# Expert rows taken from unscaled, centred activations, modulated after the gather, and two more slots for expert weights

### Which function is being tuned?

```python
x = layer_norm_2(DEEPNORM_ALPHA * x + (1.0 + gt1) * y, ln1_g[l], ln1_b[l])
h = x * (1.0 + sc2) + sh2
y = hierarchical_moe(h, router_w_group[l], router_b_group[l], router_w_expert[l],
                     router_b_expert[l], moe_w_gate[l], moe_w_up[l], moe_w_down[l])
x = layer_norm_2(DEEPNORM_ALPHA * x + (1.0 + gt2) * y, ln2_g[l], ln2_b[l])

def block_ffn(args):          # in hierarchical_moe, for the rows of one expert
    xb_i, e = args
    return (jax.nn.silu(xb_i @ w_gate[e]) * (xb_i @ w_up[e])) @ w_down[e]
```

### What does the change do?

- The rows are turned straight from the centred tiles of `x`, as soon as these exist. The root r is turned into a column (`root_col`) and applied per token by ScalarE as it evicts the rows from PSUM. `moe_h` and its eight ScalarE operations are gone.
- in_gain and in_shift are applied after the gather, when a pair's rows have been turned back: each of the two copies (ScalarE and VectorE, 128x512) becomes four operations of 128x128 with a scale and a shift per partition.
- GpSimd's multiplication of the eight tiles by r, now needed only for the residual, moves behind the first three gathers. ScalarE's ln1 gain and bias on them move into the first eight pairs, and turning x back moves from the pairs 1 to 8 to the pairs 4 to 11.
- Where `moe_h` lay there are two more slots for the first round of weights, 17 in all. Their loads wait for the last product of the projection. Afterwards 15 slots are used as before.

```diff
+EARLY_SLOTS = MOE_SLOTS + 2
...
+    def place_of(n, b0):
+        if b0 == 0 and n < EARLY_SLOTS:
+            return n
+        return (n - (EARLY_SLOTS if b0 == 0 else 0)) % MOE_SLOTS
+
+    def load_before(n, b0):
+        return n - (EARLY_SLOTS if b0 == 0 and n < EARLY_SLOTS + MOE_SLOTS else MOE_SLOTS)
+
+    def moe_tile(n, b0):
+        i = place_of(n, b0)
+        if i >= MOE_SLOTS:
+            return moe_arena[:, (i - MOE_SLOTS) * SLOT:(i - MOE_SLOTS + 1) * SLOT]
         return moe_ring[:, i, :] if i < MAIN_SLOTS else ring[:, i - MAIN_SLOTS, :]
...
     def blocks_sync(e, S, b0, b1, first=0, limit=None):
...
-                if n >= MOE_SLOTS:
-                    e.wait_ge(*S.used.at(n - MOE_SLOTS))
+                if load_before(n, b0) >= 0:
+                    e.wait_ge(*S.used.at(load_before(n, b0)))
+                elif b0 == 0 and n >= MOE_SLOTS:
+                    e.wait_ge(*products.at((("out2", D // CW - 1), 1)))
...
     def blocks_gpsimd(e, S, b0, b1):
...
         for blk in range(b0, b0 + NG):
             gather(blk)
+        if b0 == 0:
+            e.wait_ge(*rooted.at(("ln", 0)))
+            e.wait_ge(*rows_ready.at((NT - 1, 1)))
+            for k in range(KD):
+                e.tensor_tensor(x[:, k, :], x[:, k, :], ln_temp(0, 5), ALU.mult).then_inc(*in_scaled.inc(k))
...
     def blocks_tensor(e, S, b0, b1):
...
-            elif blk <= KD:
-                x_rows_tensor(e, blk - 1)
+            elif ROWS_FROM <= blk < ROWS_FROM + KD:
+                x_rows_tensor(e, blk - ROWS_FROM)
...
     def blocks_scalar(e, S, b0, b1):
...
-            e.activation(x_turned[i % 2][:, 0:T], psum[:, 0, :], ACT.Copy).then_inc(*S.copied_a.inc(blk))
+            for k in range(4):
+                c = slice(k * P, (k + 1) * P)
+                m = e.activation(x_turned[i % 2][:, c], psum[:, 0, c], ACT.Identity, scale=in_gain[:, k:k + 1],
+                                 bias=in_shift[:, k:k + 1])
+            m.then_inc(*S.copied_a.inc(blk))
...
-            if 0 < blk <= KD:
-                x_rows_scalar(e, blk - 1)
+            if blk < KD:
+                e.wait_ge(*in_scaled.at(blk))
+                e.activation(x[:, blk, :], x[:, blk, :], ACT.Identity, scale=W("ln1_g", blk, blk + 1),
+                             bias=W("ln1_b", blk, blk + 1)).then_inc(*ln_done.inc((0, blk)))
+            if ROWS_FROM <= blk < ROWS_FROM + KD:
+                for n in range(MOE_SLOTS, EARLY_SLOTS):
+                    e.wait_ge(*S.used.at(n))
+                x_rows_scalar(e, blk - ROWS_FROM)
...
     def blocks_vector(e, S, b0, b1):
...
-            e.tensor_copy(x_turned[i % 2][:, T:2 * T], psum[:, 1, :]).then_inc(*S.copied_v.inc(blk))
+            for k in range(4):
+                c = slice(k * P, (k + 1) * P)
+                m = e.tensor_scalar(x_turned[i % 2][:, T + k * P:T + (k + 1) * P], psum[:, 1, c], in_gain[:, 4 + k:5 + k],
+                                    in_shift[:, 4 + k:5 + k], ALU.mult, ALU.add)
+            m.then_inc(*S.copied_v.inc(blk))
...
     def rows_tensor(e, half):
...
-                e.wait_ge(*in_ready.at(4 * half + k))
-                m = e.transpose(psum[:, 2 + t, k * P:(k + 1) * P], moe_h[:, 4 * half + k, t * P:(t + 1) * P], K("ident"))
+                e.wait_ge(*centred.at((0, 4 * half + k)))
+                m = e.transpose(psum[:, 2 + t, k * P:(k + 1) * P], x[:, 4 * half + k, t * P:(t + 1) * P], K("ident"))
...
     def moe_tensor(e):
+        claim(e, ROOT_BANK, root_copied.at(0))
+        e.wait_ge(*rooted.at(("ln", 0)))
+        for t in range(NT):
+            m = e.transpose(psum[:, ROOT_BANK, t:t + 1], ln_temp(0, 5)[0:1, t * P:(t + 1) * P], K("ident")[0:1, 0:1])
+        m.then_inc(*root_turned.inc(0))
...
     def moe_scalar(e):
-                e.activation(rows_buf[t][:, half * T:(half + 1) * T], psum[:, 2 + t, :], ACT.Copy).then_inc(
-                    *rows_out.inc((t, half)))
-        def experts_input(k):
-            e.wait_ge(*in_scaled.at(k))
-            e.activation(moe_h[:, k, :], x[:, k, :], ACT.Identity, scale=in_gain[:, k:k + 1], bias=in_shift[:, k:k + 1]).then_inc(
-                *in_ready.inc(k))
-        for k in range(6):
-            experts_input(k)
+                e.activation(rows_buf[t][:, half * T:(half + 1) * T], psum[:, 2 + t, :], ACT.Copy,
+                             scale=root_col[:, t:t + 1]).then_inc(*rows_out.inc((t, half)))
+        e.wait_ge(*root_turned.at(0))
+        e.activation(root_col, psum[:, ROOT_BANK, 0:NT], ACT.Copy).then_inc(*root_copied.inc(0))
         rows_scalar(0)
-        for k in (6, 7):
-            experts_input(k)
         rows_scalar(1)
...
-        for k in range(KD):
-            e.activation(x[:, k, :], x[:, k, :], ACT.Identity, scale=W("ln1_g", k, k + 1), bias=W("ln1_b", k, k + 1)).then_inc(
-                *ln_done.inc((0, k)))
...
     def moe_gpsimd(e):
-        e.wait_ge(*rooted.at(("ln", 0)))
-        e.wait_ge(*router_ready.at("logits"))
-        for k in range(KD):
-            e.tensor_tensor(x[:, k, :], x[:, k, :], ln_temp(0, 5), ALU.mult).then_inc(*in_scaled.inc(k))
...
     def moe_sync(e):
+        blocks_sync(e, plain_blocks, 0, NPAIR, MOE_SLOTS, EARLY_SLOTS)
...
-        blocks_sync(e, plain_blocks, 0, NPAIR, first=MAIN_SLOTS + NSLOT)
+        blocks_sync(e, plain_blocks, 0, NPAIR, first=EARLY_SLOTS)
```

More of the change, by code:

```diff
@@ L396, in build @@
         moe_ring = sbuf("expert_ring", [P, MAIN_SLOTS, SLOT], F32, m)
-    moe_h = moe_arena[:, 0:KD * T].rearrange("p (k n) -> p k n", n=T)
     moe_tables = moe_arena[:, 26 * T:26 * T + TABLE_AT["experts"][1]]
@@ L2478, in ln_temp @@
             return out_arena[:, (48 + i % 2) * T:(49 + i % 2) * T]
-        n = (22, 23, 25)[i - 3] if which == 0 else 14 + i
-        return moe_arena[:, n * T:(n + 1) * T]
+        if i == 5:
+            return sums[0][:, 0:T]
+        return moe_arena[:, (19 + i) * T:(20 + i) * T]
     def residual_vector(e, which, d, src):
@@ L2666, in build @@
     X_BANK = 5
-    COUNT_BANK, TOKEN_BANK = 6, 5
-    def moe_tile(n):
-        i = n % MOE_SLOTS
+    ROWS_FROM = 4
+    COUNT_BANK, TOKEN_BANK, ROOT_BANK = 6, 5, 1
+    root_col = small[:, 452:452 + NT]
+    def place_of(n, b0):
[8 more added lines that the diff above has]
+            return moe_arena[:, (i - MOE_SLOTS) * SLOT:(i - MOE_SLOTS + 1) * SLOT]
         return moe_ring[:, i, :] if i < MAIN_SLOTS else ring[:, i - MAIN_SLOTS, :]
@@ L2679, in build @@
     in_scaled = signal("experts_input_scaled", same=sp_masked)
-    in_ready = signal("experts_input", same=ln_done)
+    root_turned = signal("root_transposed", same=turned)
+    root_copied = signal("root_copied", same=v_turned)
     rows_ready = signal("h_rows_transposed", same=turned)
@@ L2705, in __init__ @@
             self.full = [signal(f"{name}_expert_slot{i}_full", 16, same=plain.full[i] if plain else None)
-                         for i in range(MOE_SLOTS)]
+                         for i in range(EARLY_SLOTS)]
             self.turned, self.copied_a, self.copied_v = (signal(f"{name}_{n}") for n in ("turned", "turned_a", "turned_v"))
@@ L2750, in blocks_sync @@
                     e.wait_ge(*w_lo_ready.at(LAST_SUB[last]))
-                e.dma_start(moe_tile(n), w).then_inc(*S.full[n % MOE_SLOTS].inc(n))
+                e.dma_start(moe_tile(n, b0), w).then_inc(*S.full[place_of(n, b0)].inc(n))
     def blocks_gpsimd(e, S, b0, b1):
@@ L2794, in gate_up @@
                 for ab in range(2):
-                    e.wait_ge(*S.full[n[ab] % MOE_SLOTS].at(n[ab]))
+                    e.wait_ge(*S.full[place_of(n[ab], b0)].at(n[ab]))
                 e.wait_ge(*(S.copied_a, S.copied_v)[part].at(blk))
@@ L2800, in gate_up @@
                         m = e.matmul(psum[HALVES[ab], 2 + i % 2, :], x_turned[i % 2][:, c + ab * HALF:c + (ab + 1) * HALF],
-                                     moe_tile(n[ab])[:, k * T:(k + 1) * T], part + k == 0, part == 1 and k == 3)
+                                     moe_tile(n[ab], b0)[:, k * T:(k + 1) * T], part + k == 0, part == 1 and k == 3)
                 m.then_inc(*S.used.inc(*n, *[("gate", blk)] * part))
@@ L2822, in down @@
                         m = e.matmul(psum[HALVES[ab], 6 + half, :], hidden_T[i % 2][:, k * P + ab * HALF:k * P + (ab + 1) * HALF],
-                                     moe_tile(n[ab])[:, c:c + T], k == 0, k == 1)
+                                     moe_tile(n[ab], b0)[:, c:c + T], k == 0, k == 1)
                 m.then_inc(*S.used.inc(("down", blk, half), *n * half))
@@ L2894, in out_copy @@
                                        gate_row[:, cols], ALU.mult, ALU.mult).then_inc(*S.out.inc((blk, half)))
+        e.wait_ge(*router_scaled.at("weights"))
         turned_copy(b0)
@@ L2967, in rows_scalar @@
                 e.wait_ge(*rows_ready.at((t, half)))
-                e.activation(rows_buf[t][:, half * T:(half + 1) * T], psum[:, 2 + t, :], ACT.Copy).then_inc(
-                    *rows_out.inc((t, half)))
-        def experts_input(k):
```

(16 more changed lines are left out.)

### Where does the old version spend its time?

The page is one execution under the profiler, slowest core; times in us unless marked ns, Lnnn a source line. Parts: engine busy times, 40 slices in busy tenths (PEclk is TensorE's granted clock), DMA queues, the critical chain, the costliest instruction groups (busy, mean ns, idle before and its releaser), DMA issues. The chain is left out here.

```text
span 2694.5 us, 29422 instructions
## 1 busy us (share of the span) xinstructions
PE 2540.2 (94%) x12385; PEld 1919.2 (71%) x12385; DVE 1234.4 (46%) x1665; ACT 858.1 (32%) x1197; POOL 480.1 (18%) x370
## 2 busy tenths in 40 slices
PE   8999999999999999999999989999998999979873
PEld 6888887756888888888888756888886657744321
DVE  4333346544553434544446554553434576442213
ACT  4322242265322324322233255322223443231002
POOL 3201230002220223211230002320123113021111
PEclk9999999979999999999999988999999999989997
DMA  4222232201333323333232200233323210349995
GB/s 164 87 94 102 86 133 92 78 1 47 125 133 127 131 75 126 144 123 112 98 106 94 78 17 32 94 148 134 116 95 102 76 63 2 127 168 403 420 420 239
DMA packets 54954, 337.45 MB, mean 125 GB/s; under 512 B 8234, under 2 KB 8370, under 8 KB 17698
## 3 DMA queue, kind: packets, MB, share of 16 engines
q1 hardware_dynamic: 49634, 323.36, 31.9%
q0 software_dynamic: 5040, 12.15, 1.3%
q10 hardware_dynamic: 144, 0.00, 0.0%
HBM read 331.29 MB, written 12.59 MB: 128 GB/s over the span
## 5 line engine op out<-in xcount | busy, mean ns | idle before, releaser
L227 DVE TENSOR_TENSOR w_lo<-ring,w_hi 128x1024 fp32r<-128x1024 f32 x358 | 461.5, 1298 | 649.2 <-ACT w_hi L224 648.7
L205 PE MATMUL psum<-h_hi,w_hi 128*128 128x512 f32 x1904 | 753.2, 396 | 5.0 <-ACT h_hi L224 4.2
L205 PE MATMUL psum<-h_lo,w_hi 128*128 128x512 f32 x1904 | 744.2, 391 | 3.5 <-POOL h_lo L227 2.5
L205 PE MATMUL psum<-h_hi,w_lo 128*128 128x512 f32 x1904 | 743.5, 391 | 0.0
L224 ACT ACTIVATE w_hi<-ring 128x1024 fp32r<-128x1024 f32 x358 | 370.9, 1040 | 772.5 <-PE psum L205 710.3
L205 PEld LDWEIGHTS psum<-h_hi,w_hi 128*128 128x128 f32 x1904 | 359.0, 189 | 87.7 <-issue 12.0
L205 PEld LDWEIGHTS psum<-h_lo,w_hi 128*128 128x128 f32 x1904 | 359.0, 189 | 84.0 <-issue 6.5
L205 PEld LDWEIGHTS psum<-h_hi,w_lo 128*128 128x128 f32 x1904 | 358.8, 188 | 75.3
L205 PE MATMUL psum<-hidden_hi,w_hi 128*128 128x512 f32 x704 | 273.9, 389 | 0.0
L205 PE MATMUL psum<-hidden_lo,w_hi 128*128 128x512 f32 x704 | 273.9, 389 | 0.0
L205 PE MATMUL psum<-hidden_hi,w_lo 128*128 128x512 f32 x704 | 273.9, 389 | 0.0
(11 more groups left out here) (217 smaller groups left out, 2153.4 us busy)
## 6 DMA issues: line engine op xcount, KB each, us to landing
ring<-ffn_in SPq DMA_DIRECT2D x88, 1024.0 KB, 5.0
expert_ring<-moe_in SPq DMA_DIRECT2D x52, 1024.0 KB, 26.9
ring<-ffn_out SPq DMA_DIRECT2D x32, 1024.0 KB, 5.0
expert_ring<-moe_down SPq DMA_DIRECT2D x26, 1024.0 KB, 28.1
ring<-w_mod SPq DMA_DIRECT2D x24, 1024.0 KB, 4.8
ring<-mix_w_in SPq DMA_DIRECT2D x20, 1024.0 KB, 4.8
ring<-moe_in SPq DMA_DIRECT2D x12, 1024.0 KB, 27.6
ring<-ffn_out SPq DMA_DIRECT2D x16, 512.0 KB, 4.0
```

The lines of the kernel that those rows point to most:

```text
L205: return self.e.matmul(out, lhsT, rhs, start=start, stop=stop, skip_group_check=loose) if self.e else UNBUILT
L227: return self.e.tensor_tensor(out, a, b, op) if self.e else UNBUILT
```

### How long did it take before?

| what | value |
|---|---|
| time, median of 3 runs | 2704.56 us (2702.34 to 2705.92) |
| the profiled execution | 2696.31 us, span 2694.5 us |
| TensorE busy | 2540.2 us (94%) |
| VectorE busy | 1234.4 us (46%) |
| ScalarE busy | 858.1 us (32%) |
| GpSimd busy | 480.1 us (18%) |
| DMA | 337.45 MB, mean 125 GB/s |

### Did it help?

The edit hardly moved the run time (-0.21%).

| | before | after |
|---|---|---|
| median of 12 runs each | 2702.39 us | 2695.85 us |
| ratio, 95% interval | | 0.9979 (0.9972 to 0.9987) |
| the profiled execution's span | 2694.5 us | 2696.3 us |
| TensorE busy, share of the span | 94% | 94% |
| VectorE / ScalarE / GpSimd busy | 46 / 32 / 18% | 46 / 32 / 18% |

The change makes the kernel 5.7 us faster (0.0021 x 2702.39), 2.0 us either way; the two medians lie 6.5 us apart. The two profiled executions don't show it in their spans: the one of before is among the shortest of its kernel and the one of after the longest of its own. The part ahead of the change, which is the same in both, took 5.3 us more in the profiled run of after. So both are read from a common mark, ScalarE's copy of the layer norm's negative mean. These are its lines in the timelines of ScalarE, before and then after.

A forecast was written before the change was run, and what follows sets the result against it. The prediction took the kernel's end as bound by expert-weight loads at 410 to 420 GB/s, set by the refill's start and megabytes left. Its terms, 5.0 + 4.3 - 0.6 = 8.7 us less, gave 2696 us, between 2690 and 2701.5.

The forecast's parts named there:

- a small cost of the copies: Before the first pair: turned copies, now four pieces with gain and shift on two engines, cost about 0.6 us once.
- The two slots are worth 5.0 us: Idle DMA stretch before the refill: two further slots take 2.1 MB, removing 5.0 us from the bound stretch at 420 GB/s.
- GpSimd's multiplications stretch VectorE's small steps, which costs 4.3 us: Routing before the first gather: moving GpSimd's multiplication gives back 4.3 us, five steps at an estimated 0.85 us each.
- The refill therefore begins 3.7 us sooner (4.3 - 0.6): At the first pair's weight release: the gather comes 4.3 us earlier, less about 0.6 us for the turned copies.
- What is gained at the refill stays until the end: Bound stretch from about 2430 us: the end is set by when the refill begins and the megabytes then left.
- The later pairs have slack for the heavier copies: Pairs after the first: TensorE has slack for the four-piece copies, and the moved ScalarE work hides there too.
- The strongest way to the other side: First pairs: moved multiplication stretches small copies and weight steps up to 1 us each, delaying refill; about 2711 us; slower 0.03.

### Why was the prediction right, and where its sizes were not?

Two gains were predicted, weights loaded ahead of the stretch that the transfers bind and a shorter routing, less a small cost of the copies: 8.7 us in all, to 2696 us. The measured median is 2695.85 us; the ratio of 0.9979 makes it 5.7 us less than before (3.5 to 7.6 by the interval). Direction and time hold. Of the 8.7 us about a third didn't come. The near hit in absolute time is in part luck: the kernel before took 2702.39 us in the larger set of runs, 2.2 us less than the 2704.56 that the prediction started from. In this section, distances are counted from the layer norm's mean on ScalarE, a mark that all traces share. The refill is the first load that waits for a used slot, and the stretch runs from there to the start of the last pair's second 16 gate and up matmuls, the last weights but one.

**Main cause.** The kernel ends when 96 expert weights of 1 MB have been loaded at some 420 GB/s, and the DMA engines stood idle behind the residual because all slots were full. Two more slots carry 2.1 MB into that idle time. With the two slots taken out of the changed kernel the time went back to that of the kernel before (ratio 0.9998, interval 0.9989 to 1.0007), and the last weights but one began 275.06 us from the mark, as before the change (275.08), against 269.67 with the slots. The slots aren't the whole cause. With the slots left in and GpSimd put to work beside the routing again, the time went back as well (ratio 0.9997). Each of the two gains is about 5 us, and by the timed runs 5.1 + 4.9 - 5.7 = 4.3 us of their sum are lost to the rest of the change, where the prediction put 0.6. That is an estimate, which takes it that the parts add up, and it is uncertain by some 4 us. No run has both taken away.

**The two slots are worth 5.0 us: right.** The timed runs give 5.1 us, 3 us either way. In the traces the stretch from the first refill load to the last weights but one is 4.45 us shorter with them (219.88 against 224.33).

**GpSimd's multiplications stretch VectorE's small steps, which costs 4.3 us: right in mechanism, and in size by the traces.** In the kernel before, five such steps took 0.94, 1.32, 1.24, 0.75 and 1.44 us; once the multiplications were moved away they took 0.17, 0.29, 0.29, 0.17 and 0.43, 4.3 us less in sum, of which 4.2 were still there where the experts' count starts on TensorE. With spare multiplications of the same size put back at the old place they took 5.67 us in sum again, and the kernel took 4.9 us more than without, 3 us either way. The 0.29 us that the prediction set beside the stretched 1.24 belongs to a step that reads PSUM, and such a step took 0.29 beside GpSimd too; the right pair is the 128x128 step with both inputs in SBUF, which also takes 0.29 us once GpSimd is quiet. The Trainium skill, "SBUF — State Buffer", section "Who interferes with whom", says that an instruction of VectorE with two SBUF inputs contends with a GpSimd instruction that reads SBUF, that a cast in a two-port mode contends with GpSimd as well, and that whoever issues second blocks fully. The traces agree: the two casts (0.94 and 0.75 us) and the three steps with two SBUF inputs were stretched, the one with an input in PSUM (0.29 us) was not.

**The refill therefore begins 3.7 us sooner (4.3 - 0.6): missed, 1.9 us.** This is the step that failed. The gain of 4.2 us, read where the count of the experts starts, was spent on the way to the refill by three things. First, TensorE's matmuls inside the routing ran at a lower granted clock: those of the experts' count took 1.98 us at a clock of 0.84 instead of 1.58 at 1.00, those of the tokens 3.58 at 0.50 instead of 3.07 at 0.59. The first gather came only 3.4 us sooner. Second, the four copies with gain and shift: from the first turning to the first product 2.80 us instead of 1.90, which is 0.9 us where the prediction had 0.6 from no row; with plain copies, which leave the gain and shift out, it was 1.90 again. Third, the first pair's products up to the release of the first slots took 5.82 us at a clock of 0.63 instead of 5.18 at 0.71. 3.4 - 0.9 - 0.6 leaves 1.9. The routing's clock isn't a constant of the program: with the same code up to the first gather, the run with plain copies had 1.00 over the count, a run with only the fourth gather moved 0.50, and the changed kernel 0.84, and their first gathers came at 35.52, 37.64 and 36.64 us from the mark, which is 4.5, 2.4 and 3.4 us sooner than in the one trace of the kernel before. So the predicted 4.3 us can arrive in full, and what the clock takes of it differs from trace to trace; that the change itself lowers the clock isn't shown. The prediction took every duration of TensorE from one trace, as if a chain that moves kept its clock.

**What is gained at the refill stays until the end: missed in part.** With 15 slots the rest of the change began the refill 1.0 us sooner (50.73 against 51.70 us) and won nothing, since the stretch was 1.0 us longer (224.33 against 223.38). But two traces with the same code in the stretch, the changed kernel's and that with GpSimd's work put back, differ by 1.0 us too (219.88 and 220.89), so this loss isn't shown. The fourth gather, which now comes in behind the refill's start, changes it by less than that spread: issued ahead of the multiplications it left 219.63 us of 219.88. In the end the last pair's second 16 gate and up matmuls took 5.35 us instead of 3.65, at a granted clock of 0.68 instead of 1.00, which gave back 1.7 of the 5.4 us. They did so in three traces with 17 slots (the changed kernel, plain copies, the fourth gather moved), and not in the kernel before, with 15 slots, or with GpSimd's work put back, whose refill came latest (54.76 us). No run here tells whether that is more than chance.

**The later pairs have slack for the heavier copies: right for the whole stretch, not for the second pair.** There TensorE waited 0.99 us for the pieces and started its products 7.46 us behind the refill's start, against 6.54 with plain copies. By the end of the stretch nothing of it is seen: it was 219.69 us with plain copies and 219.88 without.

**The strongest way to the other side, that the moved multiplications stretch the first pairs' small copies and delay the refill, up to some 2711 us: not met.** The moved multiplications (9.8 us, GpSimd) lie over the first pair's copies, and these aren't stretched: the four pieces of VectorE took 1.36 us in sum over the first pair, beside GpSimd's work, and 1.36 over the second, without it. They read PSUM, as the one step that kept its 0.29 us in the routing did. The refill still came sooner, and not later.

### What carries over to other kernels?

In a stretch that is bound by transfers, find the idle time of the DMA engines ahead of it and turn free memory into buffers that are filled there: each MB moved out of the stretch is worth its transfer time, 2.4 us here (5.1 us for 2.1 MB, 3 us either way; 420 GB/s gives 5.0). A shorter chain of small steps ahead of the refill is worth only what reaches the first release, so follow it from line to line up to that release, with TensorE's matmuls in it at the clock that the windows show, and not only up to the next engine. Where runs ahead of the change differ by more than it brings, measure both traces from a common mark inside the kernel.

### What did the runs show of the hardware beyond what was expected?

- While GpSimd works through 128x512 multiplications of 1.25 us each, a VectorE cast from SBUF or a step with two SBUF operands takes 0.73 to 1.44 us, whether it is 128x4 or 128x256, and one that reads PSUM is left alone (0.29 us for 128x128, and 1.36 us for four pieces of 128x128 with or without GpSimd at work).
- In the routing, where TensorE is busy 3 to 3.5 us of every 5, the clock granted over the matmuls of the experts' count was 1.00, 0.84 and 0.50 in three profiled runs of the same code up to there, and they took 1.57, 1.98 and 3.14 us. A difference of one us behind such a stretch in a single pair of traces is no evidence.
